# Moving the bias products, dummy products and the row statistics of a hybrid decoder layer

## What was changed

- The loads of `rel`, `onehot` and `line_add` are issued by ScalarE right behind the parameters, no longer by SyncE behind the constants. ScalarE then runs one small Tanh ahead of everything else.
- `bias_lines` runs first on TensorE, without the sums by token; `warm_up(12)` follows: 12 dummy products of 128 columns, held back until the first token chunk is rounded.
- The first unit has its own loop, by feature tile and then by output half; its first 1024 weight columns are split in two quarters of 512. The second unit is split in two halves.
- `stats` sums four token tiles and the two tiles of the last 194 tokens, inside the first half of the second unit; the broadcast is one feature tile earlier in the second half. One reduction of VectorE becomes two additions, and the split of "I", 0 is moved behind the first variance.
- The sums by residue are taken on ScalarE from the token rows `XR` at TOKENS_AFTER (unit "G", 5), by Square with a running sum, with a power on GpSimd, before `XR` is scaled.

```diff
@@ SyncE
             sp.dma_start(con[:, :], A["consts"]).then_inc(con_landed, 16)
-            sp.dma_start(rel[:, :], A["rel_bias"]).then_inc(rel_landed, 16)
-            sp.dma_start(onehot[:, :], A["onehot"]).then_inc(rel_landed, 16)
-            sp.dma_start(line_add[:, :], A["line_add"]).then_inc(rel_landed, 16)
@@ ScalarE
             act.dma_start(par[:, :], A["params"]).then_inc(par_landed, 16)
+            act.dma_start(rel[:, :], A["rel_bias"]).then_inc(rel_landed, 16)
+            act.dma_start(onehot[:, :], A["onehot"]).then_inc(rel_landed, 16)
+            act.dma_start(line_add[:, :], A["line_add"]).then_inc(rel_landed, 16)
+            act.wait_ge(ones_ready, 1)
+            run(act.activation(lb_b[:, :], ones[:, 0:HH], ACT.Tanh))
             act.wait_ge(par_landed, 16)
             for i in range(4):
                 act.wait_ge(x_landed[i], 16)
                 for k in (2 * i, 2 * i + 1):
                     tell(act.activation(xw_hi[:, k, :], x_raw[:, k, :], ACT.Copy, scale=p("pre")[:, k:k + 1]), x_hi_done)
-                if i < 2:
-                    cols = slice(1024 * i, 1024 * i + 1024)
-                    act.wait_ge((first_landed, landed[0])[i], 16)
-                    tell(act.activation(w_hi[0][:, cols], raw[0][:, cols], ACT.Copy), (first_hi, hi_done)[i])
-            for ks in (slice(0, 4), slice(4, 8)):
-                tell(act.activation(x_sq[:, ks, :], x_raw[:, ks, :], ACT.Square), sq_done)
-                if ks.start == 0:
-                    high_part(AT["F", 1])
+                if i == 0:
+                    act.wait_ge(first_landed, 16)
+                    for q in range(2):
+                        cols = slice(512 * q, 512 * q + 512)
+                        tell(act.activation(w_hi[0][:, cols], raw[0][:, cols], ACT.Copy), first_hi)
+                if i == 1:
+                    act.wait_ge(landed[0], 16)
+                    tell(act.activation(w_hi[0][:, 1024:], raw[0][:, 1024:], ACT.Copy), hi_done)
+            tell(act.activation(x_sq[:, 0:4, :], x_raw[:, 0:4, :], ACT.Square), sq_done)
+            second = AT["F", 1]
+            act.wait_ge(landed[SLOT[second]], 16 * SLOT_USE[second])
+            tell(act.activation(w_hi[HI[second]][:, 0:1024], raw[SLOT[second]][:, 0:1024], ACT.Copy), first_hi)
+            tell(act.activation(w_hi[HI[second]][:, 1024:], raw[SLOT[second]][:, 1024:], ACT.Copy), hi_done)
+            tell(act.activation(x_sq[:, 4:8, :], x_raw[:, 4:8, :], ACT.Square), sq_done)
...
                 if n == TOKENS_AFTER:
                     act.wait_ge(tokens_landed, 16)
                     for r in range(RES):
+                        tell(act.activation(sq_junk[:, :], XR[:, r, :], ACT.Square, accum_out=vt[:, 4 + r:5 + r]), tokens_sq)
+                    act.wait_ge(rstd_ready, 4)
+                    for r in range(RES):
                         tell(act.activation(XR[:, r, :], XR[:, r, :], ACT.Copy, scale=rt[:, 4 + r:5 + r]), tokens_ready)
@@ VectorE
-            run(dve.tensor_reduce(x_sum[:, :], x_sq[:, 4:, :].rearrange("p k t -> p t k"), AX_X, ALU.add))
+            run(dve.tensor_tensor(x_sq[:, 4:6, :], x_sq[:, 4:6, :], x_sq[:, 6:8, :], ALU.add))
+            run(dve.tensor_tensor(x_sum[:, :], x_sq[:, 4, :], x_sq[:, 5, :], ALU.add))
             dve.wait_ge(four_ready, 1)
             tell(dve.tensor_tensor(x_sum[:, :], x_sum[:, :], sum_four[:, 0, :], ALU.add), sum_ready)
-            low_part(AT["I", 0])
...
             tell(dve.tensor_scalar(vt[:, 0:4], token_sums(0, 4), 1.0 / DM, EPS, ALU.mult, ALU.add), var_ready)
+            low_part(AT["I", 0])
             dve.wait_ge(con_landed, 16)
             dve.wait_ge(rstd_ready, 1)
             tell(dve.tensor_tensor(diag[:, :, :], bc(ident, 4), along(rt[:, 0:4], P), ALU.mult), diag_ready)
...
+                if n == TOKENS_AFTER:
+                    dve.wait_ge(tokens_sq, RES)
+                    tell(dve.tensor_scalar(vt[:, 4:8], vt[:, 4:8], 1.0 / DM, EPS, ALU.mult, ALU.add), var_ready)
@@ TensorE
+            def warm_up(products):
+                pe.wait_ge(ones_ready, 1)
+                pe.wait_ge(x_hi_done, 1)
+                for _ in range(products):
+                    pe.matmul(ps[:, 4, 0:128], ones[:, :], ones[:, :], start=True, stop=True)
+
             def bias_lines():
-                sums_by_token((4, 5, 6, 7, 8, 9))
                 pe.wait_ge(rel_landed, 48)
...
+            def first_unit():
+                for k in range(KC):
+                    pe.wait_ge(x_split, k + 1)
+                    pe.wait_ge(first_lo if k < KC // 2 else lo_done, k // 2 + 1 if k < KC // 2 else 1)
+                    for j in range(2):
+                        ins = three(ps[:, bank_of(0, j), :], [(weights(0, KC, k, slice(P * j, P * j + P)), (xw_hi[:, k, :], xw_lo[:, k, :]))],
+                                    first=k == 0, last=k == KC - 1)
+                        if k == KC - 1:
+                            ins.then_inc(unit_done, 1)
...
-                            if (n, j, k) == (1, 1, 5):
+                            if (n, j, k) == (1, 0, 6):
+                                stats()
+                            if (n, j, k) == (1, 1, 4):
                                 broadcast_rstd()
                     ins.then_inc(unit_done, 1)
-                    if (n, j) == (1, 0):
-                        stats()
-                    if (n, j) == (1, 1):
-                        bias_lines()
...
-            for n in range(N_UNITS):
+            bias_lines()
+            warm_up(12)
+            first_unit()
+            for n in range(1, N_UNITS):
```

More of the change, by code:

```diff
@@ L251, in build @@
         tap = later("tap", [P, 4, OWN])
+        sq_junk = place("sq_junk", [P, DM], F32, near_at)
         x_sum = place("x_sum", [P, SEQ], F32, table_at)
@@ L342, in build @@
             sem("ones_ready"), sem("stats_done"), sem("diag_ready"), sem("bcast_done"), sem("rstd_b_ready"))
-        var_ready, rstd_ready = sem("var_ready"), sem("rstd_ready")
+        var_ready, rstd_ready, tokens_sq = sem("var_ready"), sem("rstd_ready"), sem("tokens_sq")
         lines_done, lines_ready, table_ready = sem("lines_done"), sem("lines_ready"), sem("table_ready")
@@ L469, in _ @@
             tell(pool.tensor_tensor(xq[:, :, :], xq[:, :, :], bc(rstd_b[:, Q0:], KC), ALU.mult), xq_ready)
-            root(rt[:, 4:10], vt[:, 4:10])
+            root(rt[:, 8:10], vt[:, 8:10])
             pool.wait_ge(lines_ready, 1)
@@ L475, in _ @@
             root(rs[0:QN, 0:HH], var[0:QN, 0:HH])
+            root(rt[:, 4:8], vt[:, 4:8])
             pool.wait_ge(near_done, 1)
@@ L610, in low_part, with first_low_part @@
                                        ALU.subtract), lo_done)
+            def first_low_part(n, nth, cols):
+                dve.wait_ge(first_hi, nth)
+                tell(dve.tensor_tensor(w_lo[SLOT[n]][:, cols], raw[SLOT[n]][:, cols], w_hi[HI[n]][:, cols].bitcast(F32),
+                                       ALU.subtract), first_lo)
             run(dve.memset(zero[:, :], 0.0))
@@ L621, in _ @@
                 if k == 2:
-                    dve.wait_ge(first_hi, 1)
-                    tell(dve.tensor_tensor(w_lo[0][:, 0:1024], raw[0][:, 0:1024], w_hi[0][:, 0:1024].bitcast(F32),
-                                           ALU.subtract), first_lo)
+                    for q in range(2):
+                        first_low_part(AT["F", 0], q + 1, slice(512 * q, 512 * q + 512))
                 if k == 4:
@@ L629, in _ @@
                                               xw_hi[:, k, :].bitcast(F32), ALU.mult, ALU.subtract), x_split)
-            low_part(AT["F", 1])
+            first_low_part(AT["F", 1], 3, slice(0, 1024))
+            low_part(AT["F", 1], slice(1024, 2048))
             dve.wait_ge(sq_done, 2)
-            run(dve.tensor_reduce(x_sum[:, :], x_sq[:, 4:, :].rearrange("p k t -> p t k"), AX_X, ALU.add))
+            run(dve.tensor_tensor(x_sq[:, 4:6, :], x_sq[:, 4:6, :], x_sq[:, 6:8, :], ALU.add))
+            run(dve.tensor_tensor(x_sum[:, :], x_sq[:, 4, :], x_sq[:, 5, :], ALU.add))
             dve.wait_ge(four_ready, 1)
             tell(dve.tensor_tensor(x_sum[:, :], x_sum[:, :], sum_four[:, 0, :], ALU.add), sum_ready)
-            low_part(AT["I", 0])
             run(dve.memset(intra[:, :, :], 0.0))
@@ L652, in _ @@
             run(dve.tensor_copy(causal[:, :], c("causal")))
+            run(dve.tensor_scalar(vt[:, 8:9], token_sums(8, 9), 1.0 / DM, EPS, ALU.mult, ALU.add))
+            tell(dve.tensor_scalar(vt[0:QN, 9:10], token_sums(9, 10)[0:QN, :], 1.0 / DM, EPS, ALU.mult, ALU.add), var_ready)
             dve.wait_ge(bcast_done, 1)
@@ L702, in _ @@
                     dve.wait_ge(lines_done, 1)
-                    run(dve.tensor_scalar(vt[:, 4:9], token_sums(4, 9), 1.0 / DM, EPS, ALU.mult, ALU.add))
-                    tell(dve.tensor_scalar(vt[0:QN, 9:10], token_sums(9, 10)[0:QN, :], 1.0 / DM, EPS, ALU.mult, ALU.add), var_ready)
```

(22 more changed lines are left out.)

## The program it belongs to

```python
def rms_norm(x, w):
    xf = x.astype(jnp.float32)
    y = xf * lax.rsqrt(jnp.mean(xf * xf, axis=-1, keepdims=True) + NORM_EPS)
    return (y * w.astype(jnp.float32)).astype(x.dtype)
...
h = rms_norm(x, pre_mix_norm[l])
proj = h @ w_in[l]
attn_cols, hg_cols, gate_cols = jnp.split(proj, split_at, axis=-1)
y_attn = attention_branch(attn_cols, rel_bias)      # three windows, dilations 1, 4, 16, T5 bias
y_hgrn = hgrn2_branch(hg_cols, lbs[l], hgrn_norm[l])  # gated recurrence over all past tokens
gates = jax.nn.sigmoid(gate_cols.astype(jnp.float32)).reshape(Bn, S, 2, D_MODEL)
merged = (gates[:, :, 0] * (y_attn @ w_branch_attn[l])
          + gates[:, :, 1] * (y_hgrn @ w_branch_hgrn[l])).astype(x.dtype)
x = x + rms_norm(merged @ w_out[l], post_mix_norm[l])
h = rms_norm(x, pre_ffn_norm[l])
x = x + rms_norm(conv_ffn(h, w_up[l], conv_w[l], conv_b[l], w_down[l]), post_ffn_norm[l])
```

## Baseline

| | before |
|---|---|
| time, median of 3 | 351.8 us (350.81 to 358.1) |
| the profiled execution: its time | 354.34 us |
| its span on the slowest core (core 2) | 352.5 us |
| spans of the eight cores | 339.8 to 352.5 us |
| TensorE matmul busy | 308.8 us (88%) |
| VectorE busy / ScalarE busy | 164.2 us / 82.7 us |
| DMA, mean over the span | 245 GB/s, 86.45 MB |
| chain that ended last: PE / issue / DMA | 86% / 5% / 3% |

### One profiled run, no edit

One profiled execution on the slowest core, in us unless ns is written; L12 is line 12 of the kernel. 1 busy time (PEld: TensorE's weight loads), 2 busy tenths in 40 slices (PEclk: granted clock), 3 DMA queues, 4 the chain that ended last, 5 costly groups with the idle time before them and its releaser, 6 DMA issues.

```text
span 352.5 us, 10109 instructions; the slowest of 8 cores (339.8 to 352.5 us)
## 1 busy us (share of the span) xinstructions
PE 308.8 (88%) x4572; PEld 268.8 (76%) x4572; DVE 164.2 (47%) x306; ACT 82.7 (23%) x130; POOL 23.8 (7%) x31
## 2 busy tenths in 40 slices
PE   0399999999999999799999899876598999897992
PEld 0288899998898988689999778776498876775940
DVE  2667799803743135237576442220133654443334
ACT  0882323132030020162246342200001211100011
POOL 0060437000000010000000010000000000000000
PEclk9999989999999899899999999996658888887786
DMA  7999518996784398946776699799999999996000
GB/s 124 336 322 337 190 68 168 277 298 189 204 256 141 121 292 301 313 172 207 273 240 241 210 304 354 225 319 320 329 349 338 340 340 341 339 337 259 2 2 31
DMA packets 13035, 86.45 MB, mean 245 GB/s; under 512 B 1678, under 2 KB 1806, under 8 KB 3392
## 3 DMA queue, kind: packets, MB, share of 16 engines
q1 hardware_dynamic: 12080, 83.56, 72.4%
q0 software_dynamic: 768, 2.13, 3.1%
q10 hardware_dynamic: 144, 0.11, 0.1%
HBM read 85.51 MB, written 0.28 MB: 243 GB/s over the span
## 4 chain that ended last, share of the span: by engine, by line
PE 86%; issue 5%; DVE 3%; DMA 3%; ACT 1%; POOL 0%; SPq 0%; DVEq 0%; ACTq 0%; POOLq 0%
PE ps L902 31%; PE ps L873 11%; PE ps L874 11%; PE ps L875 11%; PE ps L1020 6%; PE ps L1131 4%; DMA raw<-in_stream 3%; PE ps L992 2%; PE ps L1049 1%; PE ps L1105 1%; PE ps L1137 1%; PE ps L911 1%; PE ps L1072 1%; PE ps L1202 1%; PE ps L1092 1%
## 5 line engine op out<-in xcount | busy, mean ns | idle before, releaser
L902 PEld LDWEIGHTS ps<-h2T,raw 128*64 128x64 f32 x1408 | 55.3, 163 | 11.5 <-issue 11.3
L873 PE MATMUL ps<-xw_hi,w_hi 128*128 128x512 f32 (+1 forms) x128 | 48.3, 377 | 14.4 <-DVE w_lo L623 14.4
L902 PE MATMUL ps<-h2T,raw 128*64 128x66 f32 x1408 | 56.3, 250 | 5.1 <-issue 4.0
L874 PE MATMUL ps<-xw_lo,w_hi 128*128 128x512 f32 (+1 forms) x128 | 47.3, 370 | 0.0
L875 PE MATMUL ps<-xw_hi,w_lo 128*128 128x512 f32 (+1 forms) x128 | 47.2, 368 | 0.0
L609 DVE TENSOR_TENSOR w_lo<-raw,w_hi 128x2048 fp32r<-128x2048 f32 (+1 forms) x12 | 26.7, 2229 | 39.0 <-ACT w_hi L493 38.8
L902 PE MATMUL ps<-xq,raw 128*64 128x66 f32 x1152 | 38.8, 231 | 2.3 <-issue 2.3
L902 PEld LDWEIGHTS ps<-xq,raw 128*64 128x64 f32 x1152 | 37.3, 145 | 4.4 <-issue 4.1
L873 PEld LDWEIGHTS ps<-xw_hi,w_hi 128*128 128x128 f32 x128 | 25.0, 195 | 18.5 <-issue 14.6
L1020 PE MATMUL ps<-raw,a_raw 128*64 128x512 f32 x88 | 27.0, 709 | 2.1 <-issue 1.8
L873 PE MATMUL ps<-w_hi,xw_hi 128*128 128x256 f32 (+1 forms) x96 | 28.1, 293 | 0.0
(11 more groups left out here) (171 smaller groups left out, 363.9 us busy)
## 6 DMA issues: line engine op xcount, KB each, us to landing
raw<-in_stream SPq DMA_DIRECT2D x74, 1024.0 KB, 9.2
x_raw<-in_xT SPq DMA_DIRECT2D x4, 512.0 KB, 11.7
XR<-in_xr SPq DMA_DIRECT2D x1, 2048.0 KB, 14.7
raw<-in_stream SPq DMA_DIRECT2D x2, 512.0 KB, 11.4
table<-lines_scratch POOLq DMA_DIRECT2D x8, 128.0 KB, 6.5
table<-lines_scratch POOLq DMA_DIRECT2D x4, 194.0 KB, 4.8
con<-in_consts SPq DMA_DIRECT2D x1, 338.5 KB, 14.3
w_ffn<-in_ffn POOLq DMA_DIRECT2D x1, 264.0 KB, 9.3
```

The lines of the kernel that those rows point to most:

```text
L873: pe.matmul(dst, w[0], mv[0], start=first and i == 0, stop=False)
L874: pe.matmul(dst, w[0], mv[1], start=False, stop=False)
L902: ins = pe.matmul(dst[64 * side:64 * side + 64, f, :], raw[SLOT[n]][:, at:at + 64], moving(k), start=first and k == 0 and f == 0, stop=las ...
```

## Measured

New time over old: 1.0215, so slower.

The changed kernel is slower. Its four times are 357.01 to 360.51 us with a median of 357.65 us, those of the kernel before have a median of 351.31 us, and the ratio is 1.0215 with a 95% interval of 1.0133 to 1.0297. Measured again later beside other runs of the kernel before, the ratio was 1.0200 (1.0109 to 1.0292), so the difference is the kernel's.

A forecast was written before the change was run, and what follows sets the result against it. TensorE was taken to bound the kernel: savings of 1.6 us (sums), 1.43 us (bias products) and 0.9 us (start) sum to 3.9 us, less 0.4 us at the tokens, giving 348.3 us, with 345.0 to 351.3 us 8 times in 10.

The forecast's parts named there:

- The start would gain 0.9 us: First unit on TensorE: 13 slow products made fast save 2.6 us, less 1.7 us for dummies ending near 16.2 us.
- Bias products off the path, 1.43 us: Bias products on TensorE move into the idle start, saving all of their 1.43 us at the high clock.
- Sums by token, 1.6 us: Behind the second unit: 12 passes cost 1.98 us; two sums stay for an estimated 0.4 us, saving 1.6 us.
- The token block costs 0.4 us: ScalarE at the tokens: some 7 us added, next K0 split ready at about 165 us when TensorE wants it; 0.4 us off.
- The adverse case of the prediction: K0 split 3 us late and dummies ending 2 us later than estimated eat the gain, giving 353 us.
- What is gained reaches the end: Later waits for the weight stream start from buffers that TensorE frees, so the gain was expected to reach the end.

The follow-up runs named there:

- the token part alone: Kernel before with only the residue sums moved to Square on ScalarE at the tokens, TensorE keeping two sums by token; ratio 1.0037 (0.9950 to 1.0124).
- the lines read earlier: Changed kernel with VectorE reading the bias lines from PSUM right behind the copy of rstd_b; one time, 355.42 us.

## Review

### Why the prediction was wrong

The main cause of the measured outcome (1.0215 times the time before, 357.65 against 351.31 us) is the token statistics moved to ScalarE, the sums of squares of the four residue groups of tokens. With only these put back on TensorE, all else of the change kept, the kernel took 0.9985 of the time before (0.9933 to 1.0037). They lengthen ScalarE's token block from 4.7 to 10.9 us. The split of the weights of K0 comes late, and with it, in VectorE's order, the reading of the keys K2; TensorE waits 2.6 to 3.0 us for these on all eight cores, and its clock is granted at half for longer in this part of the kernel (3.8 us instead of 1.7 us per core between 133 and 205 us). From the broadcast of the output norm (`diag_o`, near 135 us) to the products of the near values (`near_values`, near 200 us) TensorE took 70.4 us instead of 66.2 us (medians of the cores' own differences).

A second cause is nearly as large, on weaker evidence: the dummy products. With them alone left out, the cores ended 3.4 us sooner than in the changed kernel in the profiled executions (medians), where the token statistics put back gave 3.6 us; only one time of that kernel, 354.75 us, can be compared. A kernel with both undone was not run.

Point by point:

- *The start would gain 0.9 us, as the dummies end near 16.2 us, 1.7 us behind the old start, and 13 slow products become fast.* This step failed. It took the three small loads to be there at about 9.5 us. They landed at 11.2 to 13.2 us, beside tokens and weights issued on the other queue. The bias products took 2.29 us, not 2.8 us, and the dummies a further 4.0 to 5.1 us. The first unit started at 19.25 us instead of 13.16 us (medians of the cores). With the dummies alone left out it started at 14.31 us and reached unit HQ, the fourth in the order, 3.2 us sooner. The high clock was worth less than the time that was spent to earn it: 2.0 us from the first product to HQ (36.42 against 38.45 us), where 2.6 us were forecast. The slow products of the kernel before number 12 on its slowest core, not 13, and 9 to 13 over the eight.
- *Bias products off the path, 1.43 us.* This gain mostly did not come. At the head they took 2.29 us of their own behind loads that landed late: even without the dummies the first unit started 1.15 us later than before (14.31 against 13.16 us). With the dummies behind them they delayed it by 6.1 us instead of filling idle time.
- *Sums by token, 1.6 us.* Right in sign, too small. With the token part alone, the kernel was 3.9 us ahead at HQ. In the kernel before, the twelve passes of two columns and the bias products behind them were followed on all eight cores by a stretch at half clock (0.5 for 3.4 or 6.8 us, beginning between 39.7 and 43.6 us), which was on none when eight of the twelve were gone: the granted clock of one core from 40 to 47 us was 0.76 before and 1.00 without the residue sums.
- *The token block costs 0.4 us, since the split is ready just when TensorE wants it.* This step failed, and it is the one that decides the sign. The block's length was about right (6.2 us added, 7 forecast), and the split's low part ended at 164.4 us, near the forecast 165 us. What was missed is that the split was not what TensorE wanted first: VectorE reads K2 behind it, and TensorE computes the scores of K2 before it comes to K0. The prediction looked at one consumer, and the stall is at another. The adverse case of the prediction, a split 3 us late together with dummies that end 2 us late, gave 353 us. The dummies ended 3 us late and the stall was 2.6 to 3.0 us, and the time was still 4.7 us above that case.
- *What is gained reaches the end, since later waits for weights start from buffers that TensorE frees.* This holds in part. The loss did reach the end: 6.6 us behind at the near values, 5.6 us at the last instruction. But the later waits are not for weights. They end 1.0 to 1.7 us after a packet of instructions has been moved, and an early TensorE waited longer in the one near 140 us: 3.5 us on average with the token part alone and 3.2 us without the dummies, 2.0 us before and 2.2 us in the changed kernel. So 1 to 1.5 us of an early gain was given back there.

Between HQ and the output norm the changed kernel lost a further 1.9 us. TensorE waited 0.6 to 1.9 us near 76 us on all eight cores, for instructions and not for weights by the timing of the packets. The late start had made the broadcast 4.2 us later, and with it the bias lines and the loads of the bias table made from them, which took 16.3 us to landing (median of the 128 KB loads, 6.5 us before). With the lines read earlier these loads took 5.7 us and the waits near 76 us were gone on all eight cores, so the loads on the same DMA engines are what held the instructions up; what the waits are worth at the end is not settled.

Whether the parts add up is not settled either. By their times the token part alone (1.0037, 0.9950 to 1.0124) and the start part alone (the run with the residue sums back, which differs from it only in where the sums stand, 0.9985) both measured level with the kernel before, and together they are 2% slower. In the profiled executions they do add up: the cores end 3.4 us and 2.0 us later than before, and 5.6 us later with both. One reason for a loss beyond the sum may be, though no run tests it, that the token part alone pays for its stall with 3.9 us gained early, and that the start part, which by itself has 2.3 us to make good at HQ (58.29 against 56.03 us), takes that gain away (55.67 us with both).

### What to carry to other kernels

Before moving work to an engine with idle time, compare the length of the new block with the gaps between that engine's own deadlines, and follow each later instruction in the order of every engine behind it; the consumer that stalls need not be the one that the delayed result is for. Filling idle time at the head only pays if what fills it is ready before the real work is: dummies behind a load that lands at 11 to 13 us are a delay. A row of tiny products costs more than its own time if the clock falls behind it, so look at the granted clock after it too. And idle time that the profile puts down to nothing (issue) is not a wait for weights until the landings say so: compare its end with the packets of the instruction queue first.

### What the runs showed of the hardware

The fall of the clock behind the small products was not expected. TensorE's products of the kernel before, core 2, from 40 to 43.6 us (mean ns, idle before):

```profile
L911 PE MATMUL ps<-ones,x_sum 128*128 128x2 f32 (+1 forms) x12 | 2.1, 306 | 0.0
```

and from 43.6 to 47 us:

```profile
L873 PE MATMUL ps<-w_hi,xw_hi 128*128 128x256 f32 x5 | 2.2, 433 | 0.0
```

against 48 to 51.4 us:

```profile
L873 PE MATMUL ps<-w_hi,xw_hi 128*128 128x256 f32 x10 | 2.8, 283 | 0.0
```

and the stretch around the fall (columns as in the windows above):

```profile
40.00:43.50 3.50, 3.50 (x20) 2.97 (x19) 3.26 (x6) 2.33 (x3) 1.22 (x1) 1.00 0.27 70
43.50:47.00 3.50, 3.50 (x17) 2.93 (x15) 3.33 (x6) 0.84 (x1) 0.00 (x0) 0.51 0.56 234
```

TensorE is never idle here by the profile (3.50 us of 3.50), yet after the two-column products and the six bias products behind them (1.43 us) the granted clock is 0.51 from 43.5 to 47 us, that is 1.2 GHz, and half as many products of this line run in the same time (5 against 10). The busy time does not show that loss. How many small products it takes differs with what stands around them: twelve passes inside the second unit of the changed kernel were followed by no fall on any core, twenty (with the residue sums back) by a fall on six of eight, and four passes with the bias products behind them (the token part alone) by none. The Trainium skill, "TensorE: Matmul & The Clock Gate", Part 1, describes a gate with the two levels 1.2 and 2.4 GHz; the granted clocks of 0.5 and 1.0 here agree. Later in the run, from 234 us on, cores 2 and 3 of the kernel before also show a granted 0.81, while the other six cores and all eight of the changed kernel do not.

The waits of TensorE that the profile puts down to nothing (issue) turned out to be waits for its own instructions, which no theory had looked at. One of them on core 2 of the kernel before, and the one packet of the instruction queue in it (142.7 to 145.1 us; packets, MB, share of 16 engines):

```profile
140.72 1.97 PE L902 MATMUL ps<-xq,raw 128*64 128x66 f32 x58
145.02 3.40 PE L902 MATMUL ps<-xq,raw 128*64 128x66 f32 x70 [2.33 <-issue]
```

```profile
q8 instruction: 1, 0.02, 2.4%
```

The packet of 16 KB starts at 142.71 us, takes 0.94 us, and TensorE goes on 1.37 us after its end. Two things tie the wait to it. The place is fixed in the program and not in time: on all eight cores the wait stands behind product record 58 of this run of 128 before, behind 42 in the changed kernel (16 more records ahead of it), behind 66 without the dummies (24 fewer than in the changed kernel), behind 34 with the residue sums back (8 more). And in the traces of all eight kernels, 683 of the 688 such waits of over 0.6 us after 130 us end 1.0 to 1.7 us after a 16 KB packet of that queue. They sum to 19 to 22 us of a core's run, averaged over the cores of a kernel. That the bias table's loads delay such packets is shown by the run with the lines read earlier, where the waits near 76 us went; what delays the others is not shown.

GpSimd's power over 128x4 elements took 1.03 us on all eight cores before, and 3.07 us on all eight in the changed kernel, where it runs beside VectorE's low part of I, 0 (36.92 to 39.21 us, core 5). POOL, start and us, then VectorE:

```profile
37.03 3.07 POOL L445 TENSOR_TENSOR rt<-vt,minus_half 128x4 f32<-128x4 f32 x1 [10.83 <-DVE vt L666]
```

```profile
36.92 2.29 DVE L622 TENSOR_TENSOR w_lo<-raw,w_hi 128x2048 fp32r<-128x2048 f32 x1
```

It held the diagonal back, and TensorE waited 0.5 us for it on all cores. The Trainium skill, "GPSIMD Engine Reference", Key points, says that GpSimd shares its interfaces to SBUF with VectorE and contends with its instructions that have two inputs there; the 3.07 against 1.03 us agree with that. The power at the tokens, with no low part beside it, again took 1.0 us.

The small loads issued by ScalarE at 1.19 to 2.13 us landed only at 11.2 to 13.2 us, although they are 103 KB in all. The Trainium skill, "DMA: Bandwidth & Descriptors", Issuing engines are not separate DMA queues, says that loads of all issuing engines run on the same 16 DMA engines and interleave; a load issued on another queue was no short cut here either.
